# Up biases of 32 experts kept in SBUF and added by a selection product, in place of two row loads per job

## The edit

All biases (32 experts by 2048) are loaded once, early in the prelude, with four DMAs into 128 partitions by 1024 columns: partitions 0 to 31 hold the first half of 512 columns of gate and of up for each expert, 32 to 63 the second half, and 64 to 127 the same again. ScalarE copies all to fp32r; VectorE puts the remainder (value less its fp32r part) on partitions 64 to 127. ScalarE's write of the keys, over the raw biases, waits for that. A job's bias is now one product per bank of a 128x128 selection matrix (1 where the partition belongs to the job's expert and the column's half) with 512 columns. VectorE makes that matrix for the next job behind the activation's last product. The loads of bias rows in the loop are gone.

```diff
--- before.py
+++ after.py
@@ -190,8 +190,11 @@
         pick = lru_a[:, 6, 0:TT * CAP].rearrange("p (t c) -> p t c", t=TT)
         wpick = lru_a[:, 7, :].rearrange("p (t c) -> p t c", t=TT)
         wpickT = lru_u[:, 0, :].rearrange("p (t c) -> p t c", t=TT)
-        half_row = lambda x, k: x[0:1, k:k + 4, :].rearrange("p k t -> p (k t)")
-        bup_rows = ((half_row(lru_h, 0), half_row(lru_h, 4)), (half_row(cv, 4), half_row(lru_u, 4)))
+
+        bup_raw = keyT[:, 0:4, :].rearrange("p k t -> p (k t)")
+        bup = ctx.enter_context(nc.sbuf_tensor("bup", [P, 2 * 512], F32R))
+        sel = ctx.enter_context(nc.sbuf_tensor("sel", [P, P], F32R))
+        sel_i, sel_base, job_e = sb("sel_i", [P, P], I32), sb("sel_base", [P, P]), sb("job_e", [P, JOBS_MAX])
         more_slots = [x[:, :, :].rearrange("p k t -> p (k t)")[:, 0:CHUNK] for x in (glu, xr, gl, hT)]
         expert_slot = [ring[:, i, :] for i in range(MAIN_SLOTS)] + more_slots
         y_sb = xT[:, :, :].rearrange("p (t k) c -> p t (k c)", t=TT)
@@ -239,7 +242,8 @@
         top_ready, texp_ready, mask_ready, count_ready, htok_ready, gfin_ready = map(sem, (
             "top_ready", "texp_ready", "mask_ready", "count_ready", "htok_ready", "gfin_ready"))
         loaded = [sem(f"loaded{s}") for s in range(SLOTS)]
-        chunk_used, bias_in = sem("chunk_used"), [sem("bias_in0"), sem("bias_in1")]
+        chunk_used, bup_in, bup_hi, bup_ready, sel_ready = map(sem, (
+            "chunk_used", "bup_in", "bup_hi", "bup_ready", "sel_ready"))
         pick_ready, wpickT_done, wpickT_ready, gathered, xtok_ready, xgT_done, xg_ready = map(sem, (
             "pick_ready", "wpickT_done", "wpickT_ready", "gathered", "xtok_ready", "xgT_done", "xg_ready"))
         gclip_ready, sigm_ready, act_ready, actT_done, actT_ready = map(sem, (
@@ -346,6 +350,12 @@
                                 sp.dma_start(block_diag, src).then_inc(lruw_in, 16)
                     sp.dma_start(router[:], router_w.rearrange("(k p) e -> p k e", p=P)).then_inc(router_in, 16)
                     sp.dma_start(rb_row[:], router_b).then_inc(router_in, 16)
+                    for part in range(2):
+                        for half in range(2):
+                            src = b_up.rearrange("e (c h n) -> h e c n", c=2, h=2)[half]
+                            at = 64 * part + 32 * half
+                            sp.dma_start(bup_raw[at:at + NE, :].rearrange("e (c n) -> e c n", c=2),
+                                         src).then_inc(bup_in, 16)
                 if CHUNKS[n] in early:
                     slot = early[CHUNKS[n]]
                     sp.wait_ge(mg_done, 4)
@@ -353,13 +363,6 @@
                         wait_product(sp, "v", 3)
                     load_first(slot)
 
-            def load_bias(expert, job_parity):
-
-                for dst, col in zip(bup_rows[job_parity], (0, F)):
-                    sp.dma_start(dst, b_up[expert, col:col + F]).then_inc(bias_in[job_parity], 16)
-
-            wait_product(sp, "attn", 3)
-            load_bias(slice(0, 1), 0)
             for n in range(len(CHUNKS) - PRE_SLOTS, len(CHUNKS)):
                 former_used(n)
                 load_first(MAIN_SLOTS - PRE_SLOTS + n % PRE_SLOTS)
@@ -369,10 +372,6 @@
                 load_first(SPLIT_BUFS + b)
             load_first(14)
             load_first(15)
-            wait_product(sp, "gfin", 1)
-            load_bias(slice(1, 2), 1)
-
-
             sp.wait_ge(job_out_ready, 1)
             for half in range(2):
                 sp.dma_start(job_out[CAP * half:CAP * half + NE, :],
@@ -383,8 +382,6 @@
                 n = u * JOB_CHUNKS + c
 
                 sp.wait_ge(chunk_used, first_chunk + n + 1)
-                if c == 0:
-                    load_bias(expert, u % 2)
                 load_expert(expert, c, n % SLOTS)
 
 
@@ -424,6 +421,7 @@
             pool.affine_select(out=before[:], in_=ones[:], compare_op=ALU.is_gt, fill=0.0, base=0,
                                pattern=[[1, P]], channel_multiplier=-1).then_inc(consts, 1)
             pool.iota(iota_i[:], pattern=[[1, P]], base=0, channel_multiplier=0).then_inc(consts, 1)
+            pool.iota(sel_i[:], pattern=[[-NE, 2], [0, 64]], base=0, channel_multiplier=1).then_inc(consts, 1)
             pool.memset(glu[:, :, 0:CONF_LEFT], 0.0).then_inc(consts, 1)
             pool.memset(glu[:, :, CONF_LEFT + T:], 0.0).then_inc(consts, 1)
             pool.memset(xr[:, :, 0:LRU_LEFT], 0.0).then_inc(consts, 1)
@@ -439,7 +437,7 @@
                                        ALU.subtract).then_inc(w_lo_ready[b], 1)
             wait_product(pool, "score", 3)
             pool.memset(job_out, 0.0).then_inc(job_out_ready, 1)
-        CONSTS = 9
+        CONSTS = 10
 
 
         @block.scalar
@@ -475,6 +473,8 @@
             a.activation(lru_u[:], memT, ACT.Square).then_inc(m_sq, 1)
             a.wait_ge(lam_abs, 1)
             a.activation(lam[:, 1], lam[:, 0], ACT.Exp).then_inc(lam_exp, 1)
+            a.wait_ge(bup_in, 64)
+            a.activation(bup[:], bup_raw, ACT.Copy).then_inc(bup_hi, 1)
 
             for i in range(4):
                 split_w("xr", i)
@@ -497,6 +497,8 @@
             for i in range(4):
                 split_w(*(("k", 2), ("k", 3), ("ga", 0), ("ga", 1))[i])
                 wait_product(a, "k", i)
+                if i == 0:
+                    a.wait_ge(bup_ready, 1)
                 a.activation(keyT[:, 2 * i:2 * i + 2, :], pair(ps("k", i)), ACT.Copy).then_inc(k_ready, 1)
 
             def copy_v(i):
@@ -900,6 +902,7 @@
             wait_bank(0)
             wait_bank(1)
             pe.wait_ge(bdown_in, 32)
+            pe.wait_ge(bup_ready, 1)
 
             def run_job(g, u):
 
@@ -912,13 +915,10 @@
                     return expert_slot[slot]
 
 
-                pe.wait_ge(bias_in[u % 2], g * (16 * GROUP) + 32 * (u // 2 + 1))
-                for dst, row in ((bank_u, bup_rows[u % 2][1]), (bank_g, bup_rows[u % 2][0])):
-                    if dst is bank_g:
-                        pe.wait_ge(job_out_ready, j + 1)
-                    for half in range(2):
-                        nc.tensor.matmul(dst[CAP * half:CAP * (half + 1), :], ones[0:1, 0:CAP],
-                                         row[:, 512 * half:512 * (half + 1)], start=True, stop=False)
+                pe.wait_ge(sel_ready, j + 1)
+                nc.tensor.matmul(bank_u[:], sel[:], bup[:, 512:1024], start=True, stop=False)
+                pe.wait_ge(job_out_ready, j + 1)
+                nc.tensor.matmul(bank_g[:], sel[:], bup[:, 0:512], start=True, stop=False)
                 pe.wait_ge(xg_ready, j + 1)
                 for k in range(KT):
                     w = chunk(u, k)
@@ -1010,6 +1010,10 @@
             step(nc.vector.tensor_scalar(iota_c[:], iota_f[:], float(CAP), float(CAP), ALU.is_ge, ALU.mult))
             step(nc.vector.tensor_tensor(iota_c[:], iota_f[:], iota_c[:], ALU.subtract))
             step(nc.vector.tensor_scalar(roff[:], iota_f[:, 0:MAX_ROUNDS + 1], -float(CAP), -1.0, ALU.mult, ALU.add))
+            step(nc.vector.tensor_copy(sel_base[:], sel_i[:]))
+            step(nc.vector.tensor_scalar(sel_base[64:P, :], sel_base[64:P, :], -64.0, None, ALU.add))
+            for r in range(MAX_ROUNDS):
+                step(nc.vector.tensor_copy(job_e[:, NE * r:NE * (r + 1)], iota_f[:, 0:NE]))
             for half in range(2):
                 v.wait_ge(x_in[half], 16)
             v.wait_ge(par_in, 16)
@@ -1035,6 +1039,9 @@
             step(nc.vector.tensor_tensor(lam[:, 4], lam[:, 3], lam[:, 4], ALU.add))
             step(nc.vector.tensor_scalar(lam[:, 5], lam[:, 4], 8.0, None, ALU.mult))
             nc.vector.tensor_scalar(lam[:, 6], lam[:, 4], -8.0, None, ALU.mult).then_inc(lam_ready, 1)
+
+            v.wait_ge(bup_hi, 1)
+            nc.vector.tensor_tensor(bup[64:P, :], bup_raw[64:P, :], bup[64:P, :], ALU.subtract).then_inc(bup_ready, 1)
 
             def conv(dst, src, taps, w_col, b_col, m0, ready):
 
@@ -1263,6 +1270,13 @@
 
             pick_tokens(0)
 
+            def select_expert(j):
+
+                nc.vector.tensor_scalar(sel[:], sel_base[:], job_e[:, bass.ds(j, 1)], None,
+                                        ALU.is_equal).then_inc(sel_ready, 1)
+
+            select_expert(0)
+
             nc.vector.reduce_max(count[:, 0:1], ps("rank")[0:1, 2 * NE:3 * NE], AX.X).then_inc(rank_read, 1)
             v.wait_ge(rank_read, 1)
             step(nc.vector.tensor_scalar(count[:, 1:2], count[:, 0:1], float(CAP), 1.0, ALU.is_gt, ALU.add))
@@ -1310,6 +1324,7 @@
                 v.wait_ge(ug_ready, j + 1)
                 v.wait_ge(sigm_ready, j + 1)
                 nc.vector.tensor_tensor(act, uc, sg, ALU.mult).then_inc(act_ready, 1)
+                select_expert(v.snap((j + 1) & (NE - 1)))
                 v.wait_ge(actT_done, j + 1)
                 nc.vector.tensor_copy(actT, bank_a[:].rearrange("p (c n) -> p c n", c=4)).then_inc(actT_ready, 1)
                 copy_wpickT(v.snap(j + 2))
```

## The computation

```python
def block_step(y, blk):
    tok, wt, e = blk
    gu = t[tok] @ exp_w_up[e] + exp_b_up[e]          # exp_b_up: (32, 2048)
    g, u = jnp.split(gu, 2, axis=-1)
    g = jnp.minimum(g, SWIGLU_LIMIT)
    u = jnp.clip(u, -SWIGLU_LIMIT, SWIGLU_LIMIT)
    act = (u + 1.0) * (g * jax.nn.sigmoid(SWIGLU_ALPHA * g))
    out = act @ exp_w_down[e] + exp_b_down[e]
    return y.at[tok].add(out * wt[:, None].astype(out.dtype)), None
```

## Baseline

| what | before |
|---|---|
| time, median of 3 runs | 1464.33 us (1463.98 to 1465.67) |
| span of the profiled execution | 1461.9 us |
| TensorE busy | 1317.6 us (90%) |
| VectorE busy | 531.5 us (36%) |
| ScalarE busy | 326.1 us (22%) |
| GpSimd busy | 285.9 us (20%) |
| DMA rate, slices from about 510 to 1425 us | 388, then 415 to 419 GB/s |
| loads of 128 KB in the prelude, issue to landing | median 4.6 to 4.9 us |
| VectorE, one pass over 128x512 f32 | 692 ns |

### Profiler output for the unedited kernel

How to read it: one execution, slowest core, us unless ns; L and a number is a source line. 1 busy time by engine, 2 the same in 40 slices (tenths; PEclk the granted TensorE clock), 3 DMA queues, 4 the chain that set the end, 5 groups by cost and what they waited for, 6 DMA issues and landing times.

```text
span 1461.9 us, 17857 instructions
## 1 busy us (share of the span) xinstructions
PE 1317.6 (90%) x6920; PEld 670.3 (46%) x6920; DVE 531.5 (36%) x882; ACT 326.1 (22%) x476; POOL 285.9 (20%) x111
## 2 busy tenths in 40 slices
PE   5683757977999999999999999999999999999997
PEld 5683757877998633333333333333332333323332
DVE  5999999877423411111211121112111211112111
ACT  5332236762144211111111111111111111111111
POOL 5784656475544200000000000000000000000000
PEclk9987888998999899999999999999999999999999
DMA  8343141333773599999999999999999999999994
GB/s 239 116 137 123 58 144 34 110 117 116 259 259 117 234 388 418 415 418 419 417 417 416 418 419 418 417 417 418 419 418 417 417 419 418 418 416 419 418 419 185
DMA packets 132154, 462.66 MB, mean 316 GB/s; under 512 B 12435, under 2 KB 65811, under 8 KB 99220
## 3 DMA queue, kind: packets, MB, share of 16 engines
q1 hardware_dynamic: 131826, 460.88, 79.6%
q10 hardware_dynamic: 290, 1.26, 0.2%
HBM read 461.06 MB, written 1.05 MB: 316 GB/s over the span
## 4 chain that ended last, share of the span: by engine, by line
PE 49%; SPq 23%; DVE 17%; issue 5%; DMA 2%; POOL 2%; ACT 2%; ACTq 0%; DVEq 0%; POOLq 0%
PE bank L927 19%; SPq L327 19%; PE bank L948 9%; DVE cv L1051 6%; SPq L359 5%; PE bank L722 3%; PE bank L724 3%; PE bank L723 3%; PE bank L920 2%; POOL w_lo L438 2%; DMA ring<-in_exp_w_up 2%; PE bank L705 1%; PE y_ps L892 1%; PE bank L744 1%; PE bank L687 1%
## 5 line engine op out<-in xcount | busy, mean ns | idle before, releaser
L927 PE MATMUL bank<-ring,lru_a 128*64 128x512 f32 x1536 | 363.6, 627 | 12.1 <-DMA ring<-in_exp_w_up 12.0
L438 POOL TENSOR_TENSOR w_lo<-ring,w_hi 128x1024 fp32r<-128x1024 f32 x96 | 280.3, 2942 | 197.0 <-ACT w_hi L456 137.6
L722 PE MATMUL bank<-x_hi,w_hi 128*128 128x256 f32 x640 | 188.4, 294 | 78.2 <-POOL w_lo L438 32.1
L927 PEld LDWEIGHTS bank<-ring,lru_a 128*64 128x64 f32 x1536 | 110.8, 143 | 261.9 <-issue 222.9
L1306 DVE TENSOR_SCALAR val<-bank 128x512 f32<-128x512 f32 x32 | 22.1, 692 | 516.3 <-PE bank L927 516.3
L723 PE MATMUL bank<-x_hi,w_lo 128*128 128x256 f32 x640 | 184.6, 288 | 0.0
L948 PE MATMUL bank<-ring,lru_a 128*64 128x512 f32 x768 | 170.1, 595 | 0.0
L722 PEld LDWEIGHTS bank<-x_hi,w_hi 128*128 128x128 f32 x640 | 126.5, 198 | 82.6 <-issue 35.5
L1051 DVE SCALAR_TENSOR_TENSOR cv<-glu,par,cv 128x256 f32<-128x256 f32 x240 | 148.3, 694 | 0.0
L656 ACT ACTIVATE val<-val 128x512 f32<-128x512 f32 x32 | 20.2, 630 | 511.3 <-DVE val L1306 511.3
L724 PE MATMUL bank<-h_lo,w_hi 128*128 128x256 f32 x448 | 131.3, 293 | 0.0
(11 more groups left out here) (247 smaller groups left out, 1383.5 us busy)
## 6 DMA issues: line engine op xcount, KB each, us to landing
ring<-in_exp_w_up SPq DMA_DIRECT2D x192, 1024.0 KB, 19.0
ring<-in_exp_w_down SPq DMA_DIRECT2D x96, 1024.0 KB, 23.1
ring<-in_w_in SPq DMA_DIRECT2D x24, 1024.0 KB, 5.2
glu<-in_exp_w_up SPq DMA_DIRECT2D x16, 1024.0 KB, 15.3
xr<-in_exp_w_up SPq DMA_DIRECT2D x16, 1024.0 KB, 17.2
gl<-in_exp_w_up SPq DMA_DIRECT2D x16, 1024.0 KB, 19.0
hT<-in_exp_w_up SPq DMA_DIRECT2D x16, 1024.0 KB, 20.3
ring<-in_xa_w_kv SPq DMA_DIRECT2D x8, 1024.0 KB, 5.2
```

Source lines behind the costliest of these rows:

```text
L438: pool.tensor_tensor(w_lo[:, b, ks, :], pre_slot[n % PRE_SLOTS][:, ks, :], w_hi[:, b, ks, :], ALU.subtract).then_inc(w_lo_ready[b], 1)
L722: nc.tensor.matmul(d, w_hi[:, b, k, cols], hi[:, k, :], start=k == 0, stop=False)
L927: last = nc.tensor.matmul(dst[CAP * half:CAP * (half + 1), :], xg[:, k % 4, CAP * (k // 4):CAP * (k // 4 + 1)], w[:, col + 512 * half:col ...
```

## Measured

New time over old: 0.9941, so faster.

| | before | after |
|---|---|---|
| time, median | 1464.53 us (1463.98 to 1465.67) | 1456.13 us (1454.01 to 1457.79) |
| span of the profiled execution | 1461.9 us | 1452.1 us |
| TensorE busy | 1317.6 us | 1271.5 us |
| first refill of a slot issued | 512.49 us | 510.41 us |
| from there to the end | 949.4 us | 941.7 us |

The time over the time before is 0.9941, 95% interval 0.9927 to 0.9955: 8.4 us less between the medians. The profiled executions are 9.8 us apart; the one of after was the fastest of its four.

What follows compares the result with a forecast made beforehand. The prediction took DMA transfers to bound the expert loop, not TensorE. Its terms, -1.4 - 8 + 1.4 = -8 us, rounded down to -7, gave 1457 us, with a range from 1447 to 1465.5 us.

Steps and rivals of the forecast that it cites:

- The transfers set the pace, not TensorE: Expert loop: from 500 us on the DMA engines are full at 416 to 419 GB/s and TensorE waits for up weights.
- The bias loads cost up to 0.55 us a job, I take half: Expert loop: 0.55 us a job unexplained by up chunks, 16.5 us over 30 jobs if all bias rows'; half taken, about 8.
- A transfer of its own, unevenly spread: Expert loop: two 4 KB rows cost nothing by bytes, but each is a separate, unevenly spread transfer in the full queue.
- Job 0 starts the refills 1.4 us sooner: Loop start: the shorter bias product frees the first slot 1.4 us sooner; in the other 31 jobs this becomes waiting.
- The prelude adds 1.4 us: Prelude: ScalarE's 6 us wait for the new loads is hidden, but VectorE's added subtraction lengthens the chain by 1.4 us.
- the shelter that the forecast named: Prelude: VectorE, busy with the lambda chain until 52.6 us, should hide ScalarE's later start of about 6 us.
- The subtraction: Prelude: VectorE's subtraction over 1024 columns, behind the lambda chain, adds about 1.4 us to the chain.
- The sum: Whole kernel: -1.4 for job 0, -8 for the loads, +1.4 for the prelude, giving -8 us, rounded to -7.
- The strongest way to the other side: Bias rows cost the queue nothing and ScalarE's stall reaches the loop's start: about 1468 us; chance of slower 0.12.

## Looking back

### Why the forecast of 7 to 8 us less held, and which of its steps were off

**The main cause.** The kernel is 8.4 us faster because 60 small loads no longer stand in a full DMA queue. Each is a row that one and the same DMA engine carries, and that engine was the last to finish. Put back alone into the kernel after, two 4 KB rows a job brought the time from 1456.1 to 1463.7 us, and the time from the first refill of a weight slot to the end from 941.7 to 949.5 us (949.4 before the change). With the rows taken alone out of the kernel before, whose later jobs then add the biases of the first two experts, the time fell from 1464.5 to 1456.9 us. The two agree from both sides. The rest of the change, its prelude and its product, is small: the kernel after with the rows back took 0.9994 of the time before, with 1 inside the interval.

**"The transfers set the pace, not TensorE": right.** The rate stayed at 415 to 419 GB/s in both kernels, TensorE's busy time fell by 46 us, and its wait for up weights grew instead. The page's row of up products shows 12.1 us of idle time in the kernel before and 41.2 us in the kernel after:

```profile
L927 PE MATMUL bank<-ring,lru_a 128*64 128x512 f32 x1536 | 363.6, 627 | 12.1 <-DMA ring<-in_exp_w_up 12.0
```

```profile
L927 PE MATMUL bank<-ring,lru_a 128*64 128x512 f32 x1536 | 350.2, 599 | 41.2 <-DMA ring<-in_exp_w_up 35.6
```

The period, from the product of one up chunk to that of the same chunk in the next job, was 30.12 us in the late jobs with the old long product and no loads in the loop, with the short product 30.10 us. So a product of 1.87 us a job cut by more than half was worth nothing in the loop. But the forecast took the 16 DMA engines as one. The rate of all 16 is the same with and without the rows; what set the pace was the slowest of them, as the end of the loop shows below.

**"The bias loads cost up to 0.55 us a job, I take half": the size was right (7.7 us from first refill to end, about 8 forecast), but the half was a guess.** The forecast saw that 12 chunks leave some 0.55 us of the period of 30.37 us over (with 2.48 us a chunk, as it is written, it is 0.61; with the 2.485 us that three chunks in a row give, 0.55). It could not split this between bias rows and down chunks. The runs split it: without the rows the late period is 30.10 us, so 0.28 us was theirs. The rest is not a cost of its own: 12 chunks of 1 MB, 12.58 million bytes, at the measured 418 GB/s are 30.1 us.

**"A transfer of its own, unevenly spread": the second half of that is the cause, the first is small.** Two loads of 256 bytes a job cost 1.8 us over the loop; one load of 8 KB costs about as much as two of 4 KB (7.6 and 7.8 us); 8 KB laid over 16 partitions cost 2.7 us. A row's data is one packet and so goes by one engine.

That it is the same engine each time shows at the end of the transfers. In the kernel before, the last 6 to 7 us of them run at a share of 0.06 of the 16 engines, which is one engine, at 26 GB/s. These are stretches of 6 us near the end, all engines (busy time of each, granted clock, then DMA share and GB/s). Before the change:

```profile
1440.00:1446.00 6.00, 5.93 (x28) 1.94 (x26) 2.88 (x5) 1.23 (x2) 0.00 (x0) 1.00 0.06 26
```

In the kernel after:

```profile
1438.00:1444.00 6.00, 5.92 (x30) 2.19 (x26) 0.42 (x1) 2.48 (x3) 0.00 (x0) 1.00 0.00 0
```

With two 4 KB rows a job put back, and with one 8 KB row:

```profile
1438.00:1444.00 6.00, 5.93 (x28) 1.94 (x26) 3.14 (x6) 1.23 (x2) 0.00 (x0) 1.00 0.06 26
```

```profile
1440.00:1446.00 6.00, 5.93 (x28) 1.94 (x26) 2.69 (x5) 1.09 (x2) 0.00 (x0) 1.00 0.06 26
```

With the 8 KB laid over 16 partitions:

```profile
1441.00:1447.00 6.00, 5.92 (x30) 2.18 (x26) 0.42 (x1) 2.32 (x3) 0.00 (x0) 1.00 0.00 0
```

The lone engine stands in all three kernels with rows of 4 or 8 KB, and no such stretch in any of the four others. The other 15 engines ran ahead into the free slots, which is why the rate of all 16 hid the cost, and the one that carried the rows worked off its lag alone. By its 26 GB/s 8 KB are 0.31 us, by the rate of all 16 they would be 0.02 us. The late period, 30.10 us without rows and 30.41 us with them put back, gives 0.31 us; over the whole loop it is less, 7.8 us for 30 jobs, 0.26 us a job. Why it is less there was not followed. The Trainium skill, "DMA: Bandwidth & Descriptors", section "Why a DMA increments its semaphore by 16 and not by 1", states that a transfer issued from SyncE that is split over k engines uses the lowest-numbered k of the 16; with one engine to a row that is the same engine for all rows, and the lone engine at the end agrees.

**"Job 0 starts the refills 1.4 us sooner": right in kind, too small.** From the first gather product to the first refill the kernel before took 10.7 us (501.78 to 512.49), the kernel after 7.7 us (502.73 to 510.41), 3.0 us less. The product gave 1.1 us of it (1.87 to 0.74 us). Another 1.7 us came from a term that the forecast left out, the granted clock of TensorE: from the first up product to the first refill it took 3.67 us before and 1.97 us after. The stretch of 509 to 512 us (busy time by engine, granted clock, DMA share, GB/s), before and after:

```profile
509.00:512.00 3.00, 3.00 (x8) 0.83 (x8) 0.31 (x2) 0.04 (x1) 0.00 (x0) 0.50 0.00 0
```

```profile
509.00:512.00 3.00, 3.00 (x18) 1.04 (x16) 0.93 (x4) 0.90 (x1) 0.00 (x0) 1.00 0.14 16
```

Before, most of the first chunk after the one-row products ran at the lower of the two clocks (0.50 of full speed, 1.2 GHz), 0.85 us for each two weight loads against 0.43, and the first slot came free later. The kernel before without the loop's loads was as slow there (granted clock 0.51 from 509 to 512 us), and with the rows put back into the kernel after the clock was 1.00, so it goes with the product, not with the loads.

**"The prelude adds 1.4 us": the size held, the way there did not.** The first gather product came at 501.8 and 502.0 us in the two kernels with the old prelude, and at 502.7, 502.7, 503.5, 504.5 and 503.1 us in the five with the new one: 1.4 us later on average, with 1.8 us between executions. So few executions fix the size only roughly. Of these 1.4 us, 0.6 stood there before any bias had landed (GpSimd's first subtraction began at 25.5 and 25.7 us with the old prelude, at 25.6 to 26.8 with the new), which no step of the forecast had.

ScalarE's wait was not hidden by the shelter that the forecast named, VectorE's lambda chain until 52.6 us: the chain ended near 39.8 us, since GpSimd, which slows it (see the last section), was itself held up by ScalarE's wait. The subtraction took 3.3 us and not 1.4. VectorE reached its first convolution 9.3 us sooner (43.2 against 52.5 us), and none of that arrived. The 60 steps of the convolution, at this point in the kernel before and after:

```profile
53.91 23.84 DVE L1051 SCALAR_TENSOR_TENSOR cv<-glu,par,cv 128x256 f32<-128x256 f32 x60
```

```profile
45.87 32.36 DVE L1058 SCALAR_TENSOR_TENSOR cv<-glu,par,cv 128x256 f32<-128x256 f32 x60
```

They took 8.5 us longer. Four of GpSimd's first ten subtractions now ran beside them (from 46.6 to 57.4 us), where all ten had been over by 52.4 us before; by the 2.2 to 2.4 us that such a neighbour costs a VectorE operation, four are about 9 us. The second convolution's input was multiplied at 78.5 us in the kernel after and at 78.0 before.

**The sum** was -1.4 - 8 + 1.4, rounded to -7 and given as 1457 us. By the traces the terms are -3.0, -7.7 and +0.95 in the profiled pair (+1.4 over all executions): -9.8 us in that pair, 8.4 us between the medians. That the forecast came within 1 us is in part luck: the largest term rests on the guessed half, and the first was too small by 1.6 us. The strongest way to the other side, that the rows are free and ScalarE's stall passes to the loop, failed: the rows cost 7.7 us, and of a stall of 4.3 us (next split at 33.92 in place of 29.63 us) at most about 1 us was left at the loop's start.

### What to carry to other kernels

Where the DMA engines are full, price a small load by the bytes that it lays on one engine: a row on one partition was carried by one engine at a sixteenth of the rate, and 8 KB a job cost up to 0.31 us, in which all 16 move 130 KB. Lay it over 16 partitions (2.7 us over the loop in place of 7.8), or load all of them once ahead of the stage. The rate of all engines together does not show such a cost; a stretch at the end of the transfers with a share of one sixteenth does. Before shortening a product in such a stage, look whether the engine already waits for data: 1.1 us less a job was worth nothing after the first job.

### What the runs showed of the hardware

- Short VectorE operations of 128x16 elements took 0.17 us with GpSimd idle and up to 2.4 us beside GpSimd's 128x1024 subtractions: eight of the lambda chain took 2.2 to 2.4 us before, two in the kernel after, where GpSimd was held idle for 4.75 us by ScalarE's wait. One of the slow ones, of the kernel before:

```profile
36.27 2.38 DVE L1031 TENSOR_TENSOR lam<-lam 128x16 f32<-128x16 f32 x1
```

  The Trainium skill, "SBUF — State Buffer", section "SBUF: two separate sides", states that VectorE and GpSimd share a port pair, and that of a GpSimd instruction and a VectorE instruction with two SBUF inputs or in a two-port mode, the one that starts first holds it for its whole length and the other is fully blocked. The lengths agree, 2.3 us being about one of GpSimd's subtractions (two took 4.75 us).
- With the old product every second job lost 1.7 us of TensorE time at the lower clock: jobs of 29.83 and 28.13 us alternate before the weights run short. The stretch of 620 to 648 us (granted clock third from the end), before, with the loop's loads taken out of it, and after:

```profile
620.00:648.00 28.00, 27.93 (x124) 9.18 (x122) 4.71 (x10) 3.71 (x5) 0.00 (x0) 0.94 1.02 418
```

```profile
620.00:648.00 28.00, 27.93 (x124) 9.25 (x122) 4.71 (x10) 3.70 (x5) 0.00 (x0) 0.94 1.02 418
```

```profile
620.00:648.00 28.00, 27.72 (x132) 9.72 (x130) 4.92 (x11) 3.71 (x5) 0.00 (x0) 1.00 1.02 418
```

  Why only every second job was not settled. It cost nothing there, since the transfers set the pace (942.2 us from first refill to end with the old product and no loads, 941.7 us in the kernel after); it cost 1.7 us in the first job.
